# The last 512 tokens of x turned by DMA transposes instead of TensorE, with the constants' loads behind them

**Trace summary.** The page is one execution under the profiler, slowest core; times in us unless marked ns, Lnnn a source line. Parts: engine busy times, 40 slices in busy tenths (PEclk is TensorE's granted clock), DMA queues, the critical chain, the costliest instruction groups (busy, mean ns, idle before and its releaser), DMA issues.

```text
span 529.1 us, 9164 instructions; the slowest of 8 cores (526.2 to 529.1 us)
## 1 busy us (share of the span) xinstructions
PE 508.9 (96%) x3312; PEld 287.5 (54%) x3312; DVE 301.7 (57%) x627; ACT 177.2 (34%) x261; POOL 96.2 (18%) x123
## 2 busy tenths in 40 slices
PE   7799999999999999999998799999999999999994
PEld 3688545667767767555544344554554444444442
DVE  1545462124586698967599977666575344334533
ACT  3578642111111111053243735456651011111111
POOL 1113221017044170022125300100010000001000
PEclk9999999999999999999999899999999999999998
DMA  8997948708255270440013459796322544434542
GB/s 210 327 316 224 223 111 129 174 13 137 45 82 82 42 136 16 81 82 12 6 46 52 73 100 130 131 165 95 61 41 40 169 157 153 159 131 143 185 157 79
DMA packets 49680, 62.32 MB, mean 118 GB/s; under 512 B 35995, under 2 KB 36363, under 8 KB 49091
## 3 DMA queue, kind: packets, MB, share of 16 engines
q1 hardware_dynamic: 43715, 45.19, 32.0%
q0 software_dynamic: 5632, 16.25, 19.3%
q10 hardware_dynamic: 288, 0.29, 0.2%
HBM read 60.16 MB, written 11.13 MB: 135 GB/s over the span
## 4 chain that ended last, share of the span: by engine, by line
PE 87%; DVE 5%; DMA 3%; issue 2%; ACT 1%; POOL 1%; SPq 1%; DVEq 0%; POOLq 0%; ACTq 0%
PE pp L361 30%; PE pp L406 21%; PE pp L516 21%; PE pp L445 8%; PE pp L419 4%; DMA s_wst<-w_in 3%; DVE s_smv L905 1%; DVE s_sml L918 1%; PE pp L470 1%; PE pp L345 1%; POOL s_sml L1180 1%; DVE s_sml L930 0%; PE pp L399 0%; SPq L1312 0%; ACT s_xT L605 0%
## 5 line engine op out<-in xcount | busy, mean ns | idle before, releaser
L361 PE MATMUL pp<-s_xT,s_ring 128*128 128x512 bf16 (+2 forms) x1088 | 178.0, 320 | 7.1 <-DVE s_ring L830 2.8
L361 PEld LDWEIGHTS pp<-s_xT,s_ring 128*128 128x128 bf16 x1088 | 93.2, 98 | 87.3 <-issue 13.3
L406 PE MATMUL pp<-s_ring,s_xT 128*128 128x512 bf16 x384 | 85.0, 379 | 0.0
L406 PEld LDWEIGHTS pp<-s_ring,s_xT 128*128 128x128 bf16 x384 | 54.7, 145 | 25.7
L516 PE MATMUL pp<-s_WO,s_mixA 128*128 128x512 bf16 x256 | 60.5, 379 | 0.0
L516 PE MATMUL pp<-s_WO,s_mixB 128*128 128x512 bf16 x256 | 60.5, 379 | 0.0
L631 ACT ACTIVATE s_th<-pp 128x512 f32<-128x512 f32 x32 | 19.1, 598 | 110.6 <-PE pp L406 110.6
L861 DVE SCALAR_TENSOR_TENSOR s_X<-s_th,pp 128x256 bf16<-128x256 f32 x64 | 24.1, 416 | 50.8 <-ACT s_th L631 50.6
L724 ACT ACTIVATE s_yjunk<-s_yb 128x1024 bf16<-128x1024 f32 (+1 forms) x16 | 16.9, 1056 | 89.5 <-DVE s_yb L1022 89.5
L875 DVE TENSOR_SCALAR s_T<-s_Wl,s_M 128x384 bf16<-128x384 bf16 x128 | 41.7, 401 | 0.0
L516 PEld LDWEIGHTS pp<-s_WO,s_mixB 128*128 128x128 bf16 x256 | 25.0, 98 | 30.2
(11 more groups left out here) (121 smaller groups left out, 503.2 us busy)
## 6 DMA issues: line engine op xcount, KB each, us to landing
s_xf<-x SPq DMA_DIRECT2D x16, 512.0 KB, 16.3
s_ring<-w_in POOLq DMA_DIRECT2D x16, 512.0 KB, 8.0
s_yb<-x SPq DMA_DIRECT2D x16, 512.0 KB, 4.2
y<-s_yb SPq DMA_DIRECT2D x15, 512.0 KB, 2.9
s_wst<-w_in SPq DMA_DIRECT2D x4, 1024.0 KB, 17.1
s_WO<-w_out POOLq DMA_DIRECT2D x8, 512.0 KB, 8.0
s_vW<-w_in POOLq DMA_DIRECT2D x4, 512.0 KB, 10.7
s_st<-st SPq DMA_DIRECT2D x4, 480.0 KB, 10.1
```

Source lines behind the costliest of these rows:

```text
L361: ins = pe.matmul(out=bk[:, j * 512:j * 512 + n], lhsT=ring[:, s, k, j * 128:(j + 1) * 128], rhs=xT[:, k, col:col + n], start=(k == 0), st ...
L406: ins = pe.matmul(out=bk[:, j * 512:(j + 1) * 512], lhsT=xT[:, k, 2 * u + j:SEQ:PH], rhs=w, start=(k == 0), stop=(k == 7))
```

**Timings so far.**

- time, median of 3 (lowest, highest): 530.69 us (530.29, 536.39)
- the profiled execution: time, span of the slowest core: 530.64 us, 529.1 us
- spans of the 8 cores, granted clock: 526.2 to 529.1 us, 0.989 to 0.995
- busy: TensorE, VectorE, ScalarE, GpSimd: 508.9, 301.7, 177.2, 96.2 us
- the chain that ended last: TensorE 87%, VectorE 5%, DMA 3%
- SyncE issues the load of `wsf`, the load of `cw30`, the first load of `st`, at: 44.62, 46.87, 47.34 us
- GpSimd issues the first load of `vW2` at: 48.24 us
- scaling of x tiles 12 to 15 on VectorE starts at: 53.45, 55.14, 56.82, 58.50 us

**Computes.**

```python
def _layer(x, conv_buf, chunk_len, norm_g, w_in, ...):
    h = _rmsnorm(x, norm_g)                  # x * rsqrt(mean(x^2) + EPS) * norm_g
    z = h @ w_in                             # 1024 -> 6144
    a_val, a_gl, a_gate, b_u, b_v, b_gate = jnp.split(z, ...)
    a_in = a_val * jax.nn.sigmoid(a_gl)
    a_seq = jnp.concatenate([conv_buf, a_in], axis=1)
    a_conv = _depthwise_conv_valid(a_seq, conv_w, conv_b)      # width 31
    a_out = silu(_layernorm(a_conv, ...)) * silu(a_gate)
    gated = _spatial_gate(_layernorm(b_v, ...), w_s, b_s)      # inside chunks of 128
    b_out = b_u * gated * silu(b_gate)
    return x + jnp.concatenate([a_out, b_out], axis=-1) @ w_out, ...
# x_prompt and x_sample go through _layer; y = _rmsnorm(., final_g)
```

**Change tried.** Part 5 (tokens 1536 to 2047, tiles 12 to 15) no longer goes through TensorE and PSUM. VectorE multiplies these four tiles by the row scale and by the norm's weights `ngB` (loaded as 128 equal rows) in one operation, and SyncE issues a DMA transpose of each tile from `xh` into `xT`, once that tile is scaled. The gates of part 5 wait for these four transposes. The loads of `wsf`, `Cm`, `cbB`, `cw30` and `st` stand behind the transposes in SyncE's order. GpSimd issues the loads of `vW2` and of the conv taps `Wl` after tile 15 instead of tile 11. The sample's tile, which takes the buffer of tile 12, waits for that tile's transpose.

```diff
@@ -99,6 +99,7 @@
     fgB_d = din("fgB", [128, D])
     cbB_d = din("cbB", [128, D])
     w30B_d = din("w30B", [NS, D])
+    ngB_d = din("ngB", [128, D])
     cw30_d = din("cw30", [120, D])
 
     y_d = dout("y", [SEQ, D])
...
@@ -174,6 +175,7 @@
         WO = at("WO", r3, [128, 16, D], BF16)
 
         T = at("T", r5, [128, 2, 8, 8, LAGS], BF16)
+        ngB = at("ngB", r5, [128, D], F32)
         Wl = at("Wl", r5 + 12288, [128, 2, NG * LAGS], BF16)
         vW2 = at("vW2", r5 + 18432, [128, 2, 8, 256], BF16)
         cbB = at("cbB", r5 + 26720, [128, D], F32)
...
@@ -219,6 +221,8 @@
 
 
         d_vec = sem("d_vec")
+        d_ng = sem("d_ng")
+        d_xp = [sem("d_xp%d" % i) for i in range(4)]
         d_ws = sem("d_ws")
         d_bs = sem("d_bs")
         d_xf = [sem("d_xf%d" % i) for i in range(8)]
...
@@ -347,7 +351,7 @@
                     ins.then_inc(pe_xt, 1)
 
             def x_transposes_sample():
-                bk = bf16_of(pairs.take(pe, "xts", act_xt, 7))
+                bk = bf16_of(pairs.take(pe, "xts", act_xt, 6))
                 pe.wait_ge(dve_xh, 17)
                 for k in range(8):
                     ins = pe.transpose(out=bk[:, k * 16:k * 16 + NS], in_=xh[0:NS, 0, k * 128:(k + 1) * 128],
...
@@ -367,10 +371,14 @@
                 bk = pairs.take(pe, ("g", s, p), act_sg, i + 1)
                 if p == 0:
                     pe.wait_ge(dve_wc, s + 1)
-                if s == 0:
+                if s == 0 and p < 5:
                     pe.wait_ge(act_xt, p + 1)
-                    if p < 6:
-                        pe.wait_ge(dve_xt, p + 1)
+                    pe.wait_ge(dve_xt, p + 1)
+                if s == 0 and p == 5:
+                    for i in range(4):
+                        pe.wait_ge(d_xp[i], 16)
+                if s == 0 and p == 6:
+                    pe.wait_ge(act_xt, 6)
                 feature_major(bk, s, PARTS[p][0], PARTS[p][1]).then_inc(pe_g, 1)
 
             def row_sums():
...
@@ -547,7 +555,6 @@
             gate(3, 3)
             gate(0, 4)
             gate(1, 4)
-            x_transposes(5)
             gate(2, 4)
             gate(3, 4)
             x_transposes_sample()
...
@@ -607,7 +614,7 @@
                 ins.then_inc(act_xt, 1)
 
             def x_out_sample():
-                act.wait_ge(pe_xt, 17)
+                act.wait_ge(pe_xt, 13)
                 bk = bf16_of(pairs.of["xts"])
                 for k in range(8):
                     ins = act.activation(out=xT[:, k, SEQ:NTOK], in_=bk[:, k * 16:k * 16 + NS], func=AF.Copy,
...
@@ -767,7 +774,6 @@
             gate(0, 4)
             mean_square(16)
             gate(1, 4)
-            x_out(5)
             gate(2, 4)
             gate(3, 4)
             x_out_sample()
...
@@ -820,10 +826,18 @@
             def x_apply(t):
                 P = tile_of(t)[1]
                 dve.wait_ge(pool_x, t + 1)
-                if t >= 4:
+                if 4 <= t < 16:
                     dve.wait_ge(pe_xt, t - 3)
-                dve.tensor_scalar(out=xh[0:P, t % 4, :], in0=xf[0:P, t % 8, :], scalar1=xr[0:P, t:t + 1], scalar2=None,
-                                  op0=ALU.mult).then_inc(dve_xh, 1)
+                if t == 16:
+                    dve.wait_ge(d_xp[0], 16)
+                if t == 12:
+                    dve.wait_ge(d_ng, 16)
+                if 12 <= t < 16:
+                    dve.scalar_tensor_tensor(out=xh[:, t % 4, :], in0=xf[:, t % 8, :], scalar=xr[:, t:t + 1], in1=ngB[:],
+                                             op0=ALU.mult, op1=ALU.mult).then_inc(dve_xh, 1)
+                else:
+                    dve.tensor_scalar(out=xh[0:P, t % 4, :], in0=xf[0:P, t % 8, :], scalar1=xr[0:P, t:t + 1],
+                                      scalar2=None, op0=ALU.mult).then_inc(dve_xh, 1)
 
             def weight_cast(s):
                 dve.wait_ge(d_wst[s], 16)
...
@@ -1094,9 +1108,11 @@
                 for t in range(4 * p - 8, 4 * p - 4):
                     x_scale(t)
                     x_apply(t)
-                x_out(p)
+                if p == 4:
+                    x_out(p)
             x_scale(16)
             x_apply(16)
+            dve.wait_ge(dve_xh, 17)
             for g in range(4):
                 sample_products(g)
             conv_matrix(0)
...
@@ -1237,7 +1253,7 @@
                 P = tile_of(t)[1]
                 pool.wait_ge(dve_ms, t + 1)
                 power(xr[0:P, t:t + 1], xms[0:P, t:t + 1], P, 1, pool_x)
-                if t == 11:
+                if t == 15:
                     load_v2(4)
                     load_taps(0)
                     load_taps(1)
...
@@ -1312,6 +1328,11 @@
                 sp.dma_start(out=xf[0:P, t % 8, :], in_=x_d[t * 128:t * 128 + P, :] if t < 16 else xs_d).then_inc(
                     d_xf[t % 8], 16)
 
+            def transpose_x(t):
+                col = tile_of(t)[0]
+                sp.wait_ge(dve_xh, t + 1)
+                sp.dma_start_transpose(out=xT[:, :, col:col + 128], in_=xh[:, t % 4, :]).then_inc(d_xp[t % 4], 16)
+
             def load_gate(s):
                 sp.dma_start(out=wst[:, s, :], in_=win_d[s]).then_inc(d_wst[s], 16)
 
...
@@ -1375,6 +1396,9 @@
             load_x(7)
             for t in range(8, 17):
                 load_x(t)
+            sp.dma_start(out=ngB[:], in_=ngB_d).then_inc(d_ng, 16)
+            for t in range(12, 16):
+                transpose_x(t)
             sp.dma_start(out=wsf[:].rearrange("p h t -> p (h t)"), in_=wsT_d).then_inc(d_ws, 16)
             sp.dma_start(out=Cm[:].rearrange("p h t -> p (h t)"), in_=bsB_d).then_inc(d_bs, 16)
             sp.dma_start(out=cbB[:], in_=cbB_d).then_inc(d_cb, 16)
...
@@ -1473,6 +1497,7 @@
         "fgB": rows(inp["final_g"], 128),
         "cbB": rows(inp["conv_b"], 128),
         "w30B": rows(cw[30], NS),
+        "ngB": rows(inp["norm_g"], 128),
         "cw30": np.ascontiguousarray(np.tile(cw[0:30], (4, 1))),
         "w_in": np.ascontiguousarray(w_in),
         "w_out": np.ascontiguousarray(np.asarray(inp["w_out"], f)[0]),
```

**Outcome.** New time over old: 1.0357, so slower.

The changed kernel is slower: the ratio of its time to the time before is 1.0357, 95% interval 1.0286 to 1.0428, which is about 19 us. In four of the six executions of the changed kernel one die ran at a lower granted clock (574 to 637 us); the ratio compares the others with the undisturbed executions of the kernel before. The profiled execution took 550.2 us, where that of before took 530.64; its cores span 541.7 to 548.6 us.

The account below looks back on a forecast made before the run. TensorE, busy 96% of the span, was taken to bound the kernel. 1.8 us saved less 2 us (1 for late state products, 1 for DMA sharing) meant no measurable change: 531.0 us, range 528.6 to 535.5.

Parts of the forecast that it names:

- What TensorE saves: Last 512 tokens: removing their 32 transposes (1.95 us, about 0.16 overlapped) takes about 1.8 us from TensorE's queue.
- VectorE's scaling: Last four x tiles: two f32 operands, 1.23 us instead of 0.75 each, delay the last from 59.25 to about 61.2.
- The state loads, from issue to product: Before the sample convolution: loads issued near 65, landed 10.1 us later, last product ending near 85, about 1 us late.
- The landing of the transposes: Before the last part's gate: a transpose lands in 4.7 us, at about 66, in time by some 1.7 us.
- One microsecond for sharing, and no row with a stall of over 10 us: GpSimd's delayed conv weights share DMA engines with state loads: 1 us added; no row offers a stall over 10 us.
- The strongest way to a slower time: Last transposes and constants, crowded by conv weights, land 6 us late, stalling TensorE: 537 us; slower by over 2%: 0.04.

**Why the prediction was wrong.**

The prediction was 531.0 us, at most 535.5: no measurable change. The kernel became 3.6% slower. The main cause is that the 16 DMA engines must move the four transposes and 4.8 MB of loads (constants, sample state, conv weights, held back by 12 to 27 us) in one stretch, just ahead of the point where TensorE needs them; TensorE waited 10.1 us for the transposes and 7.5 us for the state products. Either half is enough for a loss. The loads held back alone, with TensorE's transposes kept, made the kernel 2.96% slower, and TensorE waited 15.5 us for the state products. The DMA transposes alone, with the loads issued where they stood before (but for the last two state loads, which come behind them), still cost 1.9% (0.9 to 3.0). With the constants ahead of the transposes and the conv weights held until these had landed the loss was gone (ratio 0.9983), though nothing was moved back to TensorE and the conv weights were loaded later still.

**What TensorE saves: right.** The prediction took 1.8 us from TensorE's queue. With the constants ahead of the transposes and the conv weights held until these had landed, TensorE waited for neither, and the profiled stretch from the gates of part 4 to the conv branch was 1.79 us shorter than before.

**VectorE's scaling: right.** Four dearer operations were priced at 1.23 us each by another operation with two f32 operands; they took 1.28, and the last tile was ready at 62.4, where the prediction's 61.2 and the 0.9 us by which this profile runs later make 62.1.

**The state loads, from issue to product: this step failed.** The prediction had them issued near 65, by the spacing of before, landed 10.1 us later, and all four multiplied within 10 us more: the last product would end near 85, about 1 us after TensorE wants it at 84. All three terms were too small. From the first constant to the first state load SyncE took 9.3 us instead of 2.7, of which 5.81 us went into issuing the load of the conv bias (1.22 before), so the state loads were issued from 74.78. The first two landed after 13.6 us at the median. The products took 16.0 us, from 87.74 to 103.73, since the later loads were late too. TensorE, itself held up at the gate, wanted the last product at 96.5, so 7.5 us of this are left as a wait.

The 10.1 us was the median of four loads of two kinds. The trace of the kernel before, asked for the issues from 40 to 52 us alone (count, KB each, median us to landing), shows it:

```profile
s_st<-st SPq DMA_DIRECT2D x2, 480.0 KB, 17.3
```

The first two state loads took 17.3 us at the median, where the same 4.8 MB went through full engines; the other two were issued near the end of that traffic and took 5.3. Put into the same sum, 65 + 17.3 + 10 is 92, some 8 us behind TensorE's 84. That this is near the 7.5 us of waiting is luck, since the terms came out otherwise.

**The landing of the transposes: this step failed.** The prediction took 4.7 us and had the last transpose in time by 1.7 us. 4.7 us was the median of 16 transposes of the conv output in the kernel before, and they too were of two kinds, 3.1 to 12.7 us. Asked for the issues from 300 to 310 us, when GpSimd issued no load, and from 330 to 340, when it issued three, that trace shows:

```profile
s_yt<-s_Y SPq DMA_TRANSPOSE x5, 3.3
...
s_yt<-s_Y SPq DMA_TRANSPOSE x3, 12.3
```

So the row on which the step rests held the late case already. In the changed kernel two of the four transposes took 3.1 us; the last, issued 1.5 us behind the first of GpSimd's loads, took 16.2. With those loads early the wait for the transposes fell from 10.1 to 2.0 us. With the constants ahead and the conv weights beside them it was 14.1 us; with the conv weights held until the transposes had landed there was none.

The packets tell how they delay each other. The queues of GpSimd (q0) and SyncE (q1) in the changed kernel from 70 to 76 us, with the last transpose under way (packets, MB, share of 16 engines):

```profile
q0 software_dynamic: 310, 0.92, 95.2%
q1 hardware_dynamic: 308, 0.08, 9.5%
```

The packets are equal in number, the bytes are not: those of SyncE's queue hold about 260 bytes on average here, those of GpSimd's about 3,000. A transpose has about 1,056 packets; with the engines to itself it moved that many within the 2 us from 57 to 59.

The Trainium skill, DMA: Bandwidth & Descriptors, "Queues, rings and completion order", says that each DMA engine takes turns between the queues that have work, a packet at a time. By that rule a transpose in small packets advances no faster than the other queue's larger packets let it. The trace agrees for this stretch, with 310 packets beside 308. It does not cover all of the delay: with GpSimd's loads early and the constants behind the transposes, SyncE's queue moved no packet from 54 to 59 us, though the first transpose was issued at 55.63. Why stays open.

**One microsecond for sharing, and no row with a stall of over 10 us: this step failed.** The DMA share in the page was the row that it left out. Before, the engines were at 1.03 of their time from 53 to 68 us, and at 0.54 and 0.32 in the two stretches of 8 us behind. So the engines were full for 15 us with this very work, and an estimate from that row is that loads moved behind it could be late by about as much. In the changed kernel the engines moved nothing from 50 to 56 us and were full from 66 to 88 instead. The strongest way to a slower time was named rightly, as crowded transposes and constants, but at 6 us, and as one wait or the other; two came, 10.1 and 7.5 us.

**The clock: left out.** After each wait TensorE goes on at half the clock for a while. Two stretches of the changed kernel in the first wait (busy us and count of TensorE, its weight loads, VectorE, ScalarE and GpSimd; then granted clock, DMA share, GB/s):

```profile
70.00:72.00 2.00, 0.00 (x0) 0.00 (x0) 0.00 (x0) 0.86 (x6) 0.00 (x0) 0.99 1.06 150
72.00:74.00 2.00, 0.00 (x0) 0.00 (x0) 0.00 (x0) 0.00 (x0) 0.00 (x0) 0.50 1.07 169
```

TensorE had been idle since 68.7 us; the granted clock is 0.99 from 70 to 72 and 0.50, the lower level of 1.2 GHz, from 72 to 82. The gate matmuls behind it lost 1.67 us and the sample convolution, behind the second wait, 1.68 us; there the clock was still at 0.50 from 107.5 to 109.5, in the first matmuls of the conv branch, and what these lost is not counted here. The length of the wait hardly mattered: with GpSimd's loads early a wait of 2.0 us, too, was followed by a gate of 17.26 us, its clock at 0.50 from 72 to 74, after TensorE had gone on at 70.56. The waits of 2.0 to 15.5 us in these runs cost TensorE at least 1.7 us more than their length.

**What to carry to other kernels.**

A DMA that replaces work of a busy engine has to be priced with the DMA traffic of its own stretch, and so has every load that is moved behind it: read the DMA share there, and take the landing time of the very issues that are moved, not a median over the whole kernel. Loads that an order change holds back leave the DMA engines idle first and make them the bottleneck later; put them where the engines have time. Here, with the constants ahead of the transposes and the conv weights behind them, the transposes cost nothing, and the profiled stretch was shorter by what TensorE was spared, 1.8 us; in the whole time that gain does not stand clear of the noise. Whether the constants must be ahead once the conv weights are behind was not tried.

**What was not expected of the hardware.**

GpSimd's queue takes more of the DMA engines for its bytes than SyncE's. The two queues from 54 to 70 us with DMA transposes and all loads issued where they stood before, a stretch of loads almost alone (packets, MB, share of 16 engines):

```profile
q0 software_dynamic: 523, 1.72, 72.3%
q1 hardware_dynamic: 522, 1.52, 30.9%
```

For the same number of packets and nearly the same bytes GpSimd's took 2.3 times the share. Over the whole changed kernel it was 16.25 MB in 18.3% of 548.6 us, 162 GB/s of engine time, against 46.76 MB in 32.8%, 260 GB/s, transposes included. The shares count the time of packets, which can overlap: in this stretch they add up to 103%. Full engines moved 185 GB/s from 68 to 79 us of the changed kernel, with GpSimd's loads and a transpose in flight, and 330 GB/s from 79 to 84, when these had landed. Which property of the loads makes the difference was not tried.

SyncE itself seems to be held up while its queue is crowded: issuing the load of the conv bias took 5.81 us in the changed kernel and 1.22 us before, and issuing one transpose took 1.24 us with the engines free and up to 9.37 us with all loads issued where they stood before. What stands behind it in the program is issued later too. That the crowding is the reason is inferred from when the long issues fall; no run tried it by itself.
